# A fused decoder layer on eight cores: gate units moved, stick-breaking sums in two parts, another opening and end

### Which function is being tuned?

```python
h = rms_norm(x, g_mix)
c_q, c_kv, k_r, sb_q, sb_k, sb_v, gate_a, gate_b = split(h @ w_in)
# latent attention (8 heads), causal softmax
q = rms_norm(c_q, g_q_lat) @ w_uq; kv = rms_norm(c_kv, g_kv_lat) @ w_ukv
o_a = softmax(mask(q @ k.T * scale)) @ v
# stick-breaking attention (8 heads)
z = sb_q @ sb_k.T * scale
log_one_minus = where(mask, log_sigmoid(-z), 0)
suffix = reverse_cumsum(log_one_minus) - log_one_minus
o_b = where(mask, exp(log_sigmoid(z) + suffix), 0) @ sb_v
merged = sigmoid(gate_a + b0) * (o_a @ w_a) + sigmoid(gate_b + b1) * (o_b @ w_b)
x = x + merged @ w_o
# cross-attention to the normalised memory (4 heads)
xk, xv = split(rms_norm(mem, g_mem) @ w_xkv)
x = x + (softmax(rms_norm(x, g_x) @ w_xq @ xk.T) @ xv) @ w_xo
hf = rms_norm(x, g_ffn)
x = x + (silu(hf @ w_gate) * (hf @ w_up)) @ w_down
return rms_norm(x, g_final)
```

### What was edited?

The order of the units changes: one value unit moves ahead of the gates, and the four late gate units come between the two key units, and with them TensorE's order and the slots. The memory keys now run after the scores, the memory values in parts around the stick-breaking scores and the latent output. The sigmoid of the gates is made with exp, log and exp on ScalarE; before it was exp, add and reciprocal. The sums of the stick-breaking attention multiply a high and a low part by constants in the float32r type; before they were float32 products. The products of its weights with the values start after two of the four exponentials. The opening has finer pieces of x, fewer warming products and other orders on ScalarE and VectorE. At the end, filling products run before the last two units, the last unit comes in two transfers, and the first square sums come later. The core of the diff:

```diff
-UNITS = ([("va", 4 * VC)] * 2 + [("cq", KD * QR)] + [("gate", 2048)] * 2 + [("vb", 4 * VC)] + [("gate", 2048)] * 2 + [("vb", 4 * VC)]
-         + [("sbq", 2048)] * 2 + [("uq", 2 * NH * QK)] + [("sbk", 2048)] * 2 + [("gate", 2048)] * 4 + [("xk", 2048), ("xv", 2048)]
+UNITS = ([("va", 4 * VC)] * 2 + [("cq", KD * QR)] + [("vb", 4 * VC)] + [("gate", 2048)] * 4 + [("vb", 4 * VC)]
+         + [("sbq", 2048)] * 2 + [("uq", 2 * NH * QK)] + [("sbk", 2048)] + [("gate", 2048)] * 4 + [("sbk", 2048), ("xk", 2048), ("xv", 2048)]
...
-WARM = 18
-X_CHUNKS = ((0, 1), (1, 2), (2, 4), (4, 6), (6, 8))
+WARM, FILL = 13, 6
+X_CHUNKS = ((0, 1), (1, 2), (2, 3), (3, 4), (4, 6), (6, 8))
...
-HI_SLOT = [n % 2 if SPLIT[n] < U_XK else 0 for n in range(len(SPLIT))]
+HI_SLOT = [0, 1, 0, 1, 0, 1, 0, 2, 0, 0]
...
-CYCLE = [4, 5, 6, 10, 11, 0, 12, 13, 1, 2, 3, 14, 15, 16, 17]
-SLOT = [u % S_H for u in range(U_XK)] + list(range(S_M)) + [S_H, 10, 11, 0, 12, 13, 1, 2, 3, 14, 15, 16, 17]
+CYCLE = [4, 5, 6, 11, 0, 12, 13, 1, 10, 2, 3, 14, 15, 16, 17]
+SLOT = [u % S_H for u in range(U_XK)] + list(range(S_M)) + [S_H, 11, 0, 12, 13, 1, 10, 2, 3, 14, 15, 16, 17]
@@ transfers (SyncE)
-                elif SLOT[u] >= S_SCORES:
+                elif SLOT[u] == S_SCORES:
+                    sp_q.wait_ge(unit_done, U_XV + 1)
+                elif SLOT[u] > S_SCORES:
                     sp_q.wait_ge(s_min_ok, PAIRS)
                 elif SLOT[u] == S_H:
-                    sp_q.wait_ge(unit_done, U_G[-1] + 1)
+                    sp_q.wait_ge(unit_done, U_SBK2 + 1)
@@ TensorE
             by_depth(U_CQ, h_own, 5, QR, 0, KD)
+            values(2, False)
+            row_sums(6, 1)
 
             by_columns(U_G[0], h_own, 4, 0, True, False)
             by_columns(U_G[1], h_own, 4, 2, False, False)
-            values(2, False)
...
+            for j in range(4):
+                by_columns(U_G[4 + j], h_own, 0, 2 * j, j == 0, j == 3)
             pe.wait_ge(q_rope_ok, 1)
-            sb_keys(U_SBK + 1, 5, 0, 4)
-            sb_keys(U_SBK + 1, 5, 1, 6)
+            sb_keys(U_SBK2, 5, 0, 4)
+            flip(7, dve_row[2], 4).then_inc(g_mm, 1)
+            sb_keys(U_SBK2, 5, 1, 6)
...
-            for j in range(4):
-                by_columns(U_G[4 + j], h_own, 5, 2 * j, j == 0, j == 3)
+            pe.wait_ge(mem_lo_ok, 1)
+            mem_keys(6, 5)
             pe.wait_ge(p_ok, PAIRS)
...
-            mem_keys(6, 5)
+            mem_values(7, 7, 0, 9)
...
+            for t in range(NT):
+                last = pe.matmul(ps[6][:, :], cn[:, t, :], p_t[:, t, :], start=t == 0, stop=t == NT - 1)
+            last.then_inc(o_lat_mm, 1)
+            mem_values(7, 7, 9, 4)
             pe.wait_ge(o_lat_ok, 1)
...
             last.then_inc(uv_mm, 1)
-            mem_values(7, 7)
+            mem_values(7, 7, 13, 3)
...
+            def add_product(t, w, hi, lo):
+                pe.matmul(ps[t][:, :], w[:, :], hi, start=False, stop=True, skip_group_check=True)
+                return pe.matmul(ps[t][:, :], w[:, :], lo, start=False, stop=True, skip_group_check=True)
             for n, t in enumerate((3, 2, 1, 0)):
-                last = pe.matmul(ps[t][:, :], neg_tri[:, :], sp[:, t, :], start=False, stop=True, skip_group_check=True)
+                last = add_product(t, tri_r, sp_hi[t][:, :], sp_lo[:, t, :])
...
             pe.wait_ge(f_ok, NFB)
+            ones_products(FILL)
             by_columns(U_END - 2, f_t, 5, FF // P - 4, False, True, 256)
             flip_part(5, 0, 7)
-            by_columns(U_END - 1, f_t, 6, FF // P - 4, False, True, 256)
+            ones_products(FILL)
+            w = w_raw[SLOT[U_END - 1]]
+            for kk in range(4):
+                if kk == 0:
+                    pe.wait_ge(last_in, 16)
+                if kk == 2:
+                    arrived(pe, U_END - 1)
+                for i in range(2):
+                    c = (2 * kk + i) * 256
+                    last = pe.matmul(ps[6][i * OWN:(i + 1) * OWN, 0:256], f_t[:, FF // P - 4 + kk, :], w[:, c:c + 256], start=False, stop=kk == 3)
+            last.then_inc(unit_done, 1)
+            flip_part(5, 1, 2)
             sum_squares(0)
-            flip_part(5, 1, 2)
             sum_squares(1).then_inc(end_mm, 1)
@@ ScalarE
+            act.wait_ge(g_bias_ok, 2)
+            steps.link(act.activation(sig[:, :, :], sig[:, :, :], ACT.Exp, scale=-1.0))
+            steps.link(act.activation(sig[:, :, :], sig[:, :, :], ACT.Ln, bias=one_c))
+            act.activation(sig[:, :, :], sig[:, :, :], ACT.Exp, scale=-1.0).then_inc(sig_ok, 1)
...
+                if n >= 1:
+                    soft_hi(n - 1)
+                if n == 2:
+                    act.wait_ge(o_lat_mm, 1)
+                    act.activation(o_lat[:, :], ps[6][:, :], ACT.Copy).then_inc(o_lat_ok, 1)
@@ VectorE
+            split_lo(2)
+            dve.wait_ge(rs_ok, 1)
+            dve.wait_ge(unit_done, 2)
+            for t in range(NT):
+                dve.tensor_scalar(c_raw[:, t, :], ps[t][:, 0:KVR + ROPE], rs_tok[:, t:t + 1], None, ALU.mult).then_inc(c_raw_ok, 1)
             add_squares(sq_own_ok, 1)
...
             for i in range(PAIRS):
+                if i == 2:
+                    dve.wait_ge(mem_hi_ok, 1)
+                    dve.tensor_tensor(mem_lo[:, :, :], mem_t[:, :, :], fl(mem_hi[:, :, :]), ALU.subtract).then_inc(mem_lo_ok, 1)
                 dve.wait_ge(s_mm, i + 1)
...
-            steps.link(dve.tensor_scalar(sig[:, :, :], sig[:, :, :], 1.0, None, ALU.add))
-            steps.link(dve.reciprocal(sig[:, :, :], sig[:, :, :]))
```

More of the change, by code:

```diff
@@ L115, in build @@
         ang, turns, sin_t, cos_t = (sb(n, [P, NT + 1, ROPE]) for n in ("ang", "turns", "sin_t", "cos_t"))
-        ident, ones, neg_tri, neg_ones = (sb(n, [P, P]) for n in ("ident", "ones", "neg_tri", "neg_ones"))
+        ident, ones = sb("ident", [P, P]), sb("ones", [P, P])
+        tri_r, ones_r = (sb_at(n, [P, P], F32R, at[0] + P * 4 * i) for i, n in enumerate(("tri_r", "ones_r")))
+        neg_tri, neg_ones = sb("neg_tri", [P, P]), sb("neg_ones", [P, P])
         consts = sb("consts", [P, 4])
@@ L141, in build @@
         rs_end = sb("rs_end", [P, OWN])
-        act_row = [sb(f"act_row{n}", [P, S]) for n in range(2)]
+        act_row = [sb("act_row0", [P, S])]
+        spare_rows = [slot_m, slot_m + 2 * KB] + [at[0] + 2 * KB * n for n in range(4)]
+        act_row.append(sb("act_row1", [P, S]))
         dve_row = [sb(f"dve_row{n}", [P, S]) for n in range(3)]
+        sp_hi = [sb_at(f"sp_hi{n}", [P, S], F32R, off) for n, off in enumerate(spare_rows[:4])]
+        after_hi = [sb_at(f"after_hi{n}", [P, S], F32R, off) for n, off in enumerate(spare_rows[4:])]
         rope_tmp = sb("rope_tmp", [P, 256])
@@ L164, in build @@
         probs, p_t, stick, sp = (sb_at(n, [P, NT, S], F32, a0 + 8 * KB * i) for i, n in enumerate(("probs", "p_t", "stick", "sp")))
-        sp_after = [sb_at(f"sp_after{n}", [P, S], F32, a0 + 8 * KB + 2 * KB * n) for n in range(2)]
+        sp_lo = sb_at("sp_lo", [P, NT, S], F32R, a0 + 24 * KB)
         o_lat = sb_at("o_lat", [P, S], F32, a0 + 12 * KB)
@@ L173, in build @@
         h0 = region(16 * KB)
-        w_hi = [sb_at(f"w_hi{s}", [P, 2048], F32R, h0 + 8 * KB * s) for s in range(2)]
+        w_hi = [sb_at(f"w_hi{s}", [P, 2048], F32R, off) for s, off in enumerate((h0, h0 + 8 * KB, c0))]
+        sp_after = [sb_at(f"sp_after{n}", [P, S], F32, h0 + 2 * KB * n) for n in range(2)]
+        after_lo = [sb_at(f"after_lo{n}", [P, S], F32R, h0 + 2 * KB * n) for n in range(2)]
         mem_hi = sb_at("mem_hi", [P, KD, MEM], F32R, h0 + 8 * KB)
@@ L289, in unit @@
                     sp_q.wait_ge(z_ok, NT)
-                elif SLOT[u] >= S_SCORES:
+                elif SLOT[u] == S_SCORES:
+                    sp_q.wait_ge(unit_done, U_XV + 1)
+                elif SLOT[u] > S_SCORES:
                     sp_q.wait_ge(s_min_ok, PAIRS)
                 elif SLOT[u] == S_H:
-                    sp_q.wait_ge(unit_done, U_G[-1] + 1)
+                    sp_q.wait_ge(unit_done, U_SBK2 + 1)
                 c = UNITS[u][1]
+                if u == U_END - 1:
+                    for i, done in enumerate((last_in, raw_in[SLOT[u]])):
+                        part = stream[OFFS[u] + i * P * c // 2:OFFS[u] + (i + 1) * P * c // 2]
+                        sp_q.dma_start(w_raw[SLOT[u]][:, i * c // 2:(i + 1) * c // 2], part.rearrange("(p c) -> p c", p=P)).then_inc(done, 16)
+                    return
                 sp_q.dma_start(w_raw[SLOT[u]][:, 0:c], stream[OFFS[u]:OFFS[u + 1]].rearrange("(p c) -> p c", p=P)).then_inc(raw_in[SLOT[u]], 16)
@@ L305, in va_piece @@
                                stream[OFFS[s] + P * k0 * VC:OFFS[s] + P * k1 * VC].rearrange("(p c) -> p c", p=P)).then_inc(done, 16)
[L307 to L316, removed]
+            for k in range(4):
+                x_chunk(k)
+                va_piece(0, k)
+            for n in range(2):
+                x_chunk(4 + n)
+                va_piece(1, n)
```

(94 more changed lines are left out.)

65 lines of the change are left out of this document (35 added, 30 removed).

### What did one profiled run look like?

How to read it: one execution, slowest core, us unless ns; L and a number is a source line. 1 busy time by engine, 2 the same in 40 slices (tenths; PEclk the granted TensorE clock), 3 DMA queues, 4 the chain that set the end, 5 groups by cost and what they waited for, 6 DMA issues and landing times.

```text
span 249.6 us, 3494 instructions; the slowest of 8 cores (243.3 to 249.6 us)
## 1 busy us (share of the span) xinstructions
PE 232.5 (93%) x1444; PEld 157.0 (63%) x1444; DVE 107.0 (43%) x177; ACT 78.3 (31%) x146; POOL 18.7 (7%) x34
## 2 busy tenths in 40 slices
PE   8989959999999999999999999999999999985692
PEld 8889459685888735979357966773333335653351
DVE  1399643516919175898611234314134442500012
ACT  4592177017315252249721041321211011100011
POOL 3000000589200000000000000000000000000000
PEclk9999979999999999999999999999999999999957
DMA  6999999999999158999997999999999999999401
GB/s 127 307 332 337 338 330 352 332 343 343 333 330 316 33 168 308 287 309 336 333 333 248 347 314 330 344 335 347 349 330 333 348 335 351 339 343 318 181 0 42
DMA packets 11823, 73.37 MB, mean 294 GB/s; under 512 B 1440, under 2 KB 1952, under 8 KB 3744
## 3 DMA queue, kind: packets, MB, share of 16 engines
q1 hardware_dynamic: 11664, 73.11, 87.8%
q10 hardware_dynamic: 144, 0.05, 0.1%
HBM read 72.89 MB, written 0.26 MB: 293 GB/s over the span
## 4 chain that ended last, share of the span: by engine, by line
PE 69%; DMA 16%; issue 5%; SPq 3%; ACT 3%; DVE 1%; DVEq 0%; ACTq 0%
PE ps L361 22%; DMA w_raw<-stream 16%; PE ps L334 8%; PE ps L335 8%; PE ps L336 8%; PE ps L372 6%; PE ps L403 2%; PE ps L605 2%; PE ps L581 1%; PE ps L565 1%; PE ps L344 1%; PE ps L560 1%; PE ps L538 1%; SPq L304 1%; PE ps L593 1%
## 5 line engine op out<-in xcount | busy, mean ns | idle before, releaser
L361 PE MATMUL ps<-w_raw,h_f 128*64 128x512 f32 (+1 forms) x192 | 39.4, 561 | 0.0
L915 DVE TENSOR_TENSOR w_lo<-w_raw,w_hi 128x336 fp32r<-128x336 f32 (+2 forms) x16 | 21.2, 1323 | 21.9 <-ACT w_hi L713 21.7
L361 PEld LDWEIGHTS ps<-w_raw,h_f 128*64 128x64 f32 x192 | 13.1, 137 | 21.7 <-issue 20.1
L334 PE MATMUL ps<-w_hi,h_hi 128*128 128x336 f32 x64 | 21.4, 334 | 4.0 <-DVE c_raw L959 2.9
L713 ACT ACTIVATE w_hi<-w_raw 128x336 fp32r<-128x336 f32 (+2 forms) x16 | 17.9, 1118 | 15.4 <-issue 9.6
L335 PE MATMUL ps<-w_lo,h_hi 128*128 128x336 f32 x64 | 20.9, 327 | 0.0
L336 PE MATMUL ps<-w_hi,h_lo 128*128 128x336 f32 x64 | 20.9, 327 | 0.0
L372 PE MATMUL ps<-w_raw,f_t 128*64 128x256 f32 x144 | 16.8, 382 | 3.4 <-DMA w_raw<-stream 3.4
L334 PEld LDWEIGHTS ps<-w_hi,h_hi 128*128 128x128 f32 x64 | 12.6, 197 | 6.1 <-DVE w_lo L915 3.8
L372 PEld LDWEIGHTS ps<-w_raw,f_t 128*64 128x64 f32 x144 | 10.7, 137 | 9.0 <-issue 5.3
L815 ACT ACTIVATE act_row<-ps 128x256 f32<-128x256 f32 x8 | 3.1, 384 | 41.0 <-PE ps L361 23.9
(11 more groups left out here) (224 smaller groups left out, 413.1 us busy)
## 6 DMA issues: line engine op xcount, KB each, us to landing
w_raw<-stream SPq DMA_DIRECT2D x62, 1024.0 KB, 15.9
x_t<-x SPq DMA_DIRECT2D x3, 512.0 KB, 8.9
w_raw<-stream SPq DMA_DIRECT2D x2, 672.0 KB, 22.9
mem_t<-mem SPq DMA_DIRECT2D x1, 1024.0 KB, 27.7
w_raw<-stream SPq DMA_DIRECT2D x3, 336.0 KB, 9.5
w_raw<-stream SPq DMA_DIRECT2D x1, 768.0 KB, 23.7
x_t<-x SPq DMA_DIRECT2D x2, 256.0 KB, 4.3
w_kv<-ukv SPq DMA_DIRECT2D x1, 512.0 KB, 25.1
```

Source lines behind the costliest of these rows:

```text
L334: pe.matmul(acc, l_hi, r_hi, start=start, stop=False)
L361: last = pe.matmul(ps[bank][i * OWN:(i + 1) * OWN, 0:n], acts[:, k_first + kk, :], w[:, c:c + n], start=start and kk == 0, stop=stop and k ...
L915: dve.tensor_tensor(w_lo[SLOT[u]][:, part], w_raw[SLOT[u]][:, part], fl(w_hi[HI_SLOT[s]][:, part]), ALU.subtract).then_inc(lo_ok, 1)
```

### What were the times without the change?

| | |
|---|---|
| time, median of 3 runs | 250.45 us (249.57 to 250.83) |
| profiled execution | 251.38 us, span of the slowest core 249.6 us |
| PE busy | 232.5 us (93%) |
| DVE, ACT busy | 107.0 us, 78.3 us |
| read from HBM | 72.89 MB, 293 GB/s over the span |
| chain that ended last | PE 69%, DMA 16%, issue 5% |

### What was predicted before the run?

The prediction took the bytes, the DMA's idle time before about 145 us and the tail to set the end: 250.45 us, plus 2 for a later stream end, less 2.8 at the tail, gives 249.7 us, range 246.0 to 253.0.

### Faster or slower?

Slower: a run takes 11.6% more time than it did.

The change made the kernel slower. In the first timing it took 278.42 us (277.42 to 280.66) against 250.08 us of the kernel before, a ratio of 1.116 (1.1082 to 1.1238). In that timing nearly all cores ran at a mean granted clock of about 0.87; timed again later, on the chip of the last three experiments and with its cores near 0.97, the same kernel took 1.0745 (1.0713 to 1.0777) times the 252.07 us of the kernel before, about 270.8 us. So 0.0745 x 252.07 = 18.8 us are lost at the higher clock, and 0.116 x 250.08 = 29.0 us with the lower one.

The account below looks back on a forecast made before the run.

Parts of the forecast that it names:

- a longer hole in the weight stream: Before the latent output: 11 to 12 us idle DMA there, 15 in all against 13; stream ends 1 to 3 us later.
- What sets the end: Whole kernel: the unchanged bytes, the DMA's idle time before about 145 us, and the 14.8 us tail set the end.
- When the latent output ends: Mid-kernel: the latent output, which released the early slots at 113.3 us, now ends at about 116.5 us.
- TensorE 5.3 us earlier at 60 us: Opening: most of the 2.93 us c_raw wait and the lower clock behind it go, putting TensorE 5.3 us earlier.
- The stop for the low part of the memory (mem_lo): After the scores: mem_lo takes 2.29 us on VectorE, so the first memory products start some 2.8 us after the scores.
- The latent output as the next release of slots: Mid-kernel: the 80 to 100 us hole closes but returns later, before the latent output, with 11 to 12 us idle DMA.
- The tail: Kernel end: faster last units and 1.39 us of square sums off the path, less filling products, gain 2.5 to 3 us.
- The slower end, at about 253 us through a lower clock: If the mem_lo wait lowers TensorE's clock, the latent output and transfers behind it come 3 us later still.
- the one slot fewer: Before the latent output: one slot fewer can be filled, since slot 10 now waits for the memory values.

Follow-up runs that it names:

- the last three experiments: Changed kernel unaltered, ratio 1.0745; changed kernel without both stops and with latent output earlier, 257.38 us; kernel before with a pause ahead of the gate units, ratio 1.03.

### Why was the prediction wrong?

The prediction was 249.7 us: 2 us lost by a longer hole in the weight stream, 2.8 us gained at the end. The kernel took 278.42 us, and about 270.8 us when timed again.

The main cause is that the weight stream stands still in the middle of the kernel: the changed kernel leaves the DMA idle for 30.4 us of the stretch from 70 to 150 us at a mean clock of about 0.97, against 12.0 us before. These 18.4 us are about the loss measured there (0.0745 x 252.07 = 18.8 us). The stream stands still because buffers for its next units come free late, the last of this stretch only with TensorE's latent output, which ended at 132.1 us in place of 113.3 us. In the first timing, with the clock at 0.81 from 86 us on, the latent output ended at 136.9 us and the idle time was 36.8 us; TensorE also fell behind the stream, which had landed by 259 us when the first of the last two units began at 262.8 us. The loss there was 0.116 x 250.08 = 29.0 us.

The stretch from 70 to 150 us in nine profiled kernels, on the slowest core of the profiled execution, against the loss over the kernel before (from the ratio; for the two kernels with both stops removed from one execution). The profile of the kernel before is of the first timing. A stop is a wait of TensorE, for the query's diagonal or for the low part of the memory:

| kernel | latent output ends, us | DMA idle, us | GB/s | loss, us |
|---|---|---|---|---|
| before | 113.3 | 12.0 | 282 | 0 |
| before, 6 us pause ahead of the latent query | 123.7 | 23.2 | 237 | 8.4 |
| before, 6 us pause ahead of the gate units | 123.8 | 23.2 | 233 | 7.6 |
| changed, both stops removed, latent output earlier | 118.6 | 17.6 | 261 | 5.3 |
| changed, both stops removed | 121.6 | 17.6 | 246 | 7.7 |
| changed, second split later | 127.9 | 27.2 | 217 | 12.9 |
| changed, stops filled with products | 130.9 | 29.6 | 205 | 16.3 |
| changed, clock about 0.97 | 132.1 | 30.4 | 200 | 18.8 |
| changed, clock 0.81 from 86 us | 136.9 | 36.8 | 180 | 29.0 |

On each of the eight cores of all nine, the idle time is the end of the latent output less 99 to 104.5 us: whatever delays that output lengthens the hole by about as much. Where two idle shares are the same, the rate tells the kernels apart. The two pauses cost some 3 us less than the 11.2 us that they add to the idle time, since the slow last units of the slowest core (2.57 and 3.61 us) were not slow there.

Point by point:

- **What sets the end: right.** The prediction named the bytes, the idle time of the stream and the tail. The bytes stayed at 72.89 MB, and the loss follows the idle time. From 150 to 200 us the stream moved at 331 to 343 GB/s in all nine kernels, however long its hole had been, so a hole is not made up. The Trainium skill (HBM Reference, Specifications (TRN2)) gives about 358 GB/s as the effective bandwidth per core, which the trace comes near.
- **When the latent output ends: the step that failed.** The prediction had it end at about 116.5 us, 3 us later than before, and counted 15 us of idle stream in all from that. The link between the two held (101.5 us apart, as in the table). The time did not: 132.1 us and 30.4 us of idle stream, and 136.9 and 36.8 us in the first timing. Of the 15.6 us between 116.5 and 132.1, by the timelines, 4.0 are a gain of the opening that did not arrive, 4.0 a stop that was not seen, 0.9 a longer wait for the low part of the memory, and about 6 a clock of 0.50 to 0.69 behind the three waits: the products of the two halves of the first key unit took 14.6 us for 11.7 us before, and the query with the gate units 10.2 us and the memory keys 7.3 us for 8.4 and 5.9 us in the kernel with both stops removed.
- **TensorE 5.3 us earlier at 60 us: wrong.** The wait for c_raw did go (2.93 to 0.24 us), and the value unit began at 26.69 us in place of 33.84 us. But the first unit of the stick-breaking keys landed at about 55.5 us, TensorE waited 2.78 us for its low part, and it began that unit at 59.9 us in place of 61.3 us (60.0 us in the later timing). Of the 5.3 us, 1.3 to 1.4 were left.
- **The stop ahead of the latent query was not seen at all.** It was 5.70 us at 72 us in the first timing and 4.0 us in the later one. The prediction took the order on TensorE and the slots, and left out that ScalarE and VectorE take their work in order. With four gate units ahead of it, the second key unit lands at 72.26 us, and both engines waited for it with the query's diagonal, the form of the query that TensorE multiplies next, behind it. With the two splits moved behind that work alone the kernel took 265.2 us in place of about 270.8 us.
- **The stop for the low part of the memory (mem_lo): right.** It was put at 2.8 us and was 3.70 us; with mem_lo made first as well, the time fell from 265.2 to 259.7 us, in one execution.
- **The latent output as the next release of slots: right.** With both stops gone it still ended at 121.6 us, 5 us behind the 116.5 us. The four gate units ahead of the second key unit were in the prediction's sum; what was not is that the first key unit began at 61.5 us, no earlier than before, and that its first products, at a lower clock behind a wait of 4.3 us, took 7.1 us for 5.7 us. With the latent output put ahead of the stick-breaking scores, the median span of the cores fell from 256.5 to 251.2 us.
- **The tail: 2.5 to 3 us predicted, 0.4 us measured, from a reading of one core.** From the first of the last two units, or the filling products ahead of it, to the end it took 249.6 - 234.83 = 14.8 us before and 275.6 - 261.23 = 14.4 us after. The units were faster (1.90 us each for 2.57 and 3.61 us), but on the other seven cores of the kernel before they had not been slow, and the tail there was 11.9 to 12.2 us. The filling products were counted as if they ran in a wait; here they stood in the chain with 1.53 + 1.34 us. The square sums left the path, but the copy and transpose of the last unit (0.39 + 0.45 us) came into it.
- **The slower end, at about 253 us through a lower clock: the right direction, far too small.** It had the clock fall once for 3 us. The clock was at 0.81 for most of 163 us. That the lateness alone costs most of it is shown by the kernel with its stops filled with products of ones: TensorE at 1.00 from 70 to 150 us, and still 16.3 us lost.

What stays open: the last 5 us (257.4 us with both stops removed and the latent output earlier, against 252.1 us). The filling products stand in the chain at its end with 1.53 + 1.34 us. Candidates for the rest are the wait for the first key unit that stayed (2.9 us on the slowest core) with the lower clock behind it, the gate units ahead of the second key unit and the one slot fewer; neither the old order of the units nor the end without its filling products was tried alone. And what brings the 0.81: neither a pause of 6 us before the key products nor one before the gate products did it in the kernel before, and the changed kernel ran without it in another timing.

### What carries over to other kernels?

When a unit moves in a stream that several engines consume in order, its new landing time has to be followed through each engine's own queue: what stands behind the wait for it is late too, even if it needs nothing of it. With a stream that moves no faster after a hole, count its idle time to the next release of a buffer; an engine that gets there earlier gains nothing unless it releases earlier, and a stop of that engine comes back at the end with interest (8.4 us for 6.0). Filling products belong only where the engine waits anyway, and a slow piece at the end is worth pricing only after a look at whether the other cores show it too.

### What was not expected of the hardware?

The clock of 0.81 does not belong to the kernel alone: the changed kernel ran at a mean of about 0.87 in one timing and at 0.961 to 0.986 in another, on a chip that the first need not have been. The kernel before, with TensorE busy for 93% of the slowest core's span and about as long on the other seven, stayed at 0.973 to 0.998 in every execution whose clocks are on record. The Trainium skill (TensorE: Matmul & The Clock Gate, Part 1) advises to budget the 13/16 clock for sustained dense products on all cores; the figure agrees with the 0.81, the kernel before does not agree with the advice. Nor was it always a whole die, as the Trainium skill has it there: in one execution of the first timing cores 2 and 3 had a mean of 0.965 and 0.982 and spans of 266.8 and 258.5 us, and cores 0 and 1 of the same die 0.864 and 0.865, with 273.5 and 274.8 us.

A stop of 6.0 us cost the kernel before 8.4 us: the clock was 0.50 for 2 us behind it and 0.61 for 2 us more, and the next buffers came free later by both.
